# Forgetting attention: the projection blocks dealt unevenly over the sixteen steps of a pair of heads

## The diff under test

A table is changed: how many projection blocks each step gets. The sum over sixteen steps stays 72. Against the table before, by step of the pair: one block fewer in steps 0, 1, 9, 11 and 13, one more in steps 4, 6, 7, 14 and 15. The order of the blocks and everything else is as before.

```diff
-FOX_FILL = [4, 5] * 32 + [8] * 3
+FOX_FILL = [3, 4, 4, 5, 5, 5, 5, 6, 4, 4, 4, 4, 4, 4, 5, 6] * 4 + [8] * 3
 FOX_FILL_UNITS = list(range(4, 17))
```

## The computation

```python
y = jnp.einsum('bld,de->ble', xn, w_in)         # q|k|v|forget logits | q|k|v of the window branch | two gates
...
c = jnp.cumsum(lf_all, axis=1)                  # lf: log of the forget gate
...
s = jnp.einsum('bqhd,bkhd->bhqk', q_blk, k_all) * scale
bias = jnp.transpose(cq_blk, (0, 2, 1))[:, :, :, None] - c_k
s = jnp.where(mask[None, None], s + bias, -jnp.inf)
p = jax.nn.softmax(s, axis=-1)
o = jnp.einsum('bhqk,bkhd->bqhd', p, v_all)
...
mix = (sigmoid(g_a) * (o_fox @ w_o_fox) + sigmoid(g_b) * (o_swa @ w_o_swa)) @ w_out
h = h + rmsnorm(mix);  h = h + rmsnorm(relu(rmsnorm(h) @ w_up)**2 @ w_down)
```

## Where the time went without the edit

| | |
|---|---|
| time, median of 3 runs (lowest to highest) | 1681.5 us (1680.49 to 1682.11) |
| profiled execution: its time, its span | 1680.76 us, 1679.0 us |
| TensorE matmul busy | 1651.5 us (98%) |
| VectorE busy | 1083.5 us (65%) |
| ScalarE busy | 775.8 us (46%) |
| GpSimd busy | 310.2 us (18%) |
| granted TensorE clock, mean | 0.999 |
| steps of the forgetting attention, 68 to 386 us of the span: TensorE matmul, weight load, ScalarE busy | 313.37, 301.50, 230.42 of 318 us |

### Profiler output for the unedited kernel

How to read it: one execution, slowest core, us unless ns; L and a number is a source line. 1 busy time by engine, 2 the same in 40 slices (tenths; PEclk the granted TensorE clock), 3 DMA queues, 4 the chain that set the end, 5 groups by cost and what they waited for, 6 DMA issues and landing times.

```text
span 1679.0 us, 27411 instructions
## 1 busy us (share of the span) xinstructions
PE 1651.5 (98%) x9540; PEld 1489.3 (89%) x9540; DVE 1083.5 (65%) x2322; ACT 775.8 (46%) x1630; POOL 310.2 (18%) x438
## 2 busy tenths in 40 slices
PE   8999999999999999999999999999999999999998
PEld 8999999999999988989988899888888888888886
DVE  7556666553999744454445597888877667774744
ACT  6477777765777533352233333222222334443521
POOL 1311111115333211124532230000000000000242
PEclk9999999999999999999999999999999999999999
DMA  5221212231222554563443422444432763444641
GB/s 187 77 61 41 79 47 59 67 110 36 74 57 67 163 179 160 160 210 123 147 140 111 134 85 94 131 144 144 144 131 105 258 220 111 132 149 125 192 163 75
DMA packets 164314, 205.34 MB, mean 122 GB/s; under 512 B 16152, under 2 KB 113240, under 8 KB 164208
## 3 DMA queue, kind: packets, MB, share of 16 engines
q1 hardware_dynamic: 164208, 203.97, 38.0%
HBM read 144.85 MB, written 57.28 MB: 120 GB/s over the span
## 4 chain that ended last, share of the span: by engine, by line
PE 80%; DVE 9%; ACT 4%; issue 4%; POOL 2%; DMA 0%; DVEq 0%; ACTq 0%; SPq 0%; POOLq 0%
PE gb L503 8%; PE gb L3173 6%; PE gb L2290 5%; PE sc L3173 5%; PE gb L2825 4%; PE gb L2661 4%; PE sc L2825 4%; PE tp L3173 4%; PE tp L2825 4%; PE tp L798 3%; PE sc L2449 3%; PE tp L2449 3%; PE gb L930 3%; PE gb L931 2%; PE gb L932 2%
## 5 line engine op out<-in xcount | busy, mean ns | idle before, releaser
L930 PE MATMUL gb<-Xh,wh 128*128 128x384 f32 (+1 forms) x504 | 175.9, 349 | 0.0
L489 POOL TENSOR_TENSOR wl<-raw,wh 128x256 fp32r<-128x256 f32 x168 | 125.0, 775 | 264.2 <-ACT wh L474 175.4
L931 PE MATMUL gb<-Xh,wl 128*128 128x384 f32 (+1 forms) x504 | 170.7, 339 | 0.0
L932 PE MATMUL gb<-Xl,wh 128*128 128x384 f32 (+1 forms) x504 | 170.7, 339 | 0.0
L3297 POOL TENSOR_TENSOR wl<-raw,wh 128x1024 fp32r<-128x1024 f32 x2 | 5.3, 2626 | 559.0 <-ACT wh L3288 559.0
L503 PE MATMUL gb<-Xh,wh 128*128 128x384 f32 (+1 forms) x288 | 103.9, 361 | 0.0
L503 PE MATMUL gb<-Xh,wl 128*128 128x384 f32 (+1 forms) x288 | 97.4, 338 | 0.0
L503 PE MATMUL gb<-Xl,wh 128*128 128x384 f32 (+1 forms) x288 | 97.3, 338 | 0.0
L930 PEld LDWEIGHTS gb<-Xh,wh 128*128 128x128 f32 x504 | 95.0, 189 | 0.1
L931 PEld LDWEIGHTS gb<-Xh,wl 128*128 128x128 f32 x504 | 95.0, 188 | 0.0
L932 PEld LDWEIGHTS gb<-Xl,wh 128*128 128x128 f32 x504 | 94.8, 188 | 0.0
(11 more groups left out here) (548 smaller groups left out, 4777.4 us busy)
## 6 DMA issues: line engine op xcount, KB each, us to landing
zr<-u_scr SPq DMA_DIRECT2D x91, 256.0 KB, 3.0
raw<-in_w_in SPq DMA_DIRECT2D x70, 256.0 KB, 3.2
u_scr<-ustore SPq DMA_DIRECT2D x26, 576.0 KB, 3.6
u_scr<-ustore SPq DMA_DIRECT2D x13, 768.0 KB, 3.2
sig_scr<-sig SPq DMA_DIRECT2D x16, 576.0 KB, 3.1
raw<-in_w_up SPq DMA_DIRECT2D x36, 256.0 KB, 4.4
kc<-in_cache_fox_k SPq DMA_DIRECT2D x8, 1024.0 KB, 5.6
vc<-in_cache_fox_v SPq DMA_DIRECT2D x8, 1024.0 KB, 7.6
```

What stands on the lines that cost most here:

```text
L489: nc.gpsimd.tensor_tensor(wl[U.slot][:, q], raw[U.slot][:, q], wh[U.slot][:, q].bitcast(F32), ALU.subtract).then_inc(w_lo if x == 3 else w ...
L930: nc.tensor.matmul(gb[c][:, 0:x1 - x0], wh[U.slot][:, ws], Xh3[:, k, x0:x1], start=(k == 0), stop=False)
L931: nc.tensor.matmul(gb[c][:, 0:x1 - x0], wl[U.slot][:, ws], Xh3[:, k, x0:x1], start=False, stop=False)
L932: last = nc.tensor.matmul(gb[c][:, 0:x1 - x0], wh[U.slot][:, ws], Xl3[:, k, x0:x1], start=False, stop=(k == KT - 1))
```

## Measured

Run time stayed within half a per cent, up by 0.26%.

The changed kernel takes 1685.43 us (median of 14 runs, 1683.29 to 1687.46), the kernel before 1681.15 us (14 runs beside them, 1679.55 to 1682.18): 1.0026 times as long, 95% interval 1.0018 to 1.0033, or 4.3 us slower.

A forecast was written before the change was run, and what follows sets the result against it. TensorE was taken to bound these steps, so only its pauses could be won: nearly 1 us per pair, 3.8 us over four pairs, less 1 us for shortened steps, gives 2.8 us and 1678.7 us, range 1676.0 to 1681.8.

The forecast's parts named there:

- The steps that lose a block ... have little ACT work ...; I set 1 us against it: Steps 0, 1, 9, 11 and 13: little ACT work, though step 13 still splits K and Q; 1 us of loss allowed.
- The forecast's own way to the slower side: Shorter steps 0, 1 and 13 no longer cover turn-to-values latency: 0.5 us each in four pairs, 6 us; 1683.7 us.
- The term of 0.4 us per pair at the copies of V: Before step 5's turns, TensorE pauses while V is copied out; one more block in step 4 covers it, about 0.4 us per pair.
- A quarter of the 4.2 us of waits at the copies of K: Step 6 pause, TensorE's weight loads behind ACT's K copies: a quarter won through ACT's lag made good, 0.25 us per pair.
- Half of the 2.4 us of waits behind VectorE's score reduction: TensorE's weight loads behind VectorE's score reduction, 2.4 us over four pairs: perhaps half won, 0.3 us per pair.

## Looking back

### Why the prediction was wrong

It forecast 1678.7 us, 2.8 us faster, as the sum of 3.8 us of pauses filled and 1 us lost in the shortened steps. The chip gave 1685.43 against 1681.15 us, 4.3 us slower. In what follows a block is three matmuls of the input projection, 0.525 us of TensorE's time, and a turn is a transpose of probabilities. In steps 2 to 4 of the sixteen steps of a pair of heads ACT (ScalarE) also copies the transposed V out of PSUM, in steps 5 to 7 K. Losses and gains are measured between marks, the start of the last score matmul of each step, less the blocks in between.

**The main cause: steps 0, 1 and 9 of each pair of heads lost blocks that hid waits, most of them waits for the two PSUM banks of the turns.** In steps 1 and 9 the last 128 query rows of a head are transposed in three rounds through two banks, so round three needs the bank of round one, and the next step's first round that of round two. VectorE frees the second bank only after its score reduction, which itself waits for round three. In the profile after, that way takes 1.51 us (round three at 191.06, next round at 192.57 us); three blocks covered it (1.70 us from round three to the next round before), two don't. Step 9 lost 0.55 us in each pair, 2.2 us in all, and steps 0 and 1 together 0.9 us, 3.7 us in all. Of the 3.7 the first pair's 0.95 us are not these banks: there the pipeline starts, and TensorE's first turns wait until GpSimd has zeroed the end of a buffer, which it does at 78.5 us of the span in both kernels; TensorE now comes 1.1 us earlier.

Five runs show it. With VectorE's low part of round two put ahead of the reduction, and the new table kept, the kernel took 1681.90 us, 3.5 us less than the changed kernel, while the same edit with the old table gave nothing (1680.36 against 1680.70 us). With the block of step 9 alone put back it took 1683.26 us, 2.56 us over the kernel before measured beside it, where the changed kernel was 4.28 us over its own. The old table with steps 1 and 9 alone shortened took 1682.90 us, 1.7 us more than before; its trace had 0.39 us of new pause in step 1 and 0.54 us in step 9 of the second pair, and 0.53 us won back at the copies of V, where one of the two blocks had gone. No end of a projection unit (24 blocks) moved in that run, so the one that the change moves in each pair, from step 1 to step 2, is not what costs. Step 0 alone, its block moved to step 2, cost no time (1680.93 us): its trace had 0.52 us of new pause too, but the pause at the copies of V went in exchange. In the changed kernel that pause was already filled by the block of step 4, so step 0's loss counts in full.

**"The steps that lose a block ... have little ACT work ...; I set 1 us against it": the step that failed.** The prediction looked at how busy ACT is in a step, not at which wait ends last there. Steps 1 and 9 have little ACT work, but the third round and VectorE's order put a latency there that TensorE can only cover with work of its own. The profile before showed almost no wait of this kind (0.2 us in all of TensorE's matmuls for VectorE's low parts of turns, 0.5 us in its weight loads), but the blocks were what kept it at nothing. The loss was 3.7 + 2.2 = 5.9 us where 1 us had been set.

**The forecast's own way to the slower side was nearly what happened.** It said 0.5 us of new pause at each of steps 0, 1 and 13 in four pairs, 6 us, because the shorter steps no longer cover the latency from the turns to the product with the values. That blocks cover a latency behind the turns is right, and 5.9 us of pauses came. But the wait is mainly that of the next turns for a bank, of which the values' later start is only a part (0.19 of the 0.55 us in step 9), and the steps are 0, 1 and 9. That the sums lie so close is in part luck. Its time, 1683.7 us, was 1.7 us short of the measured one, because it still counted the full gain. Step 13 may be as sensitive: with steps 11 and 13 shortened and step 14 not lengthened, the run that gave steps 0, 1 and 9 their blocks back shows +0.53 us from step 14 to 15, and the change itself, which lengthens step 14, +0.02 us. No run shortened step 13 alone.

**The term of 0.4 us per pair at the copies of V: right.** The pause before the turns of step 5 went; the stretch gained 0.53 us in three pairs and 0.22 us in the first, 1.8 us in all, where 1.6 us had been forecast. But it is not the block of step 4 that matters. In pairs two to four the way from the mark of step 2 to that of step 5 took 12.84 to 12.88 us in every run, with 12, 13 or 14 blocks in it: 14 after the change and in the two runs that put a block into step 2, 13 before, 12 in the run that took one block each from steps 2 and 3. There TensorE is paced by the other two engines, and one block more, in step 2 or in step 4, is free; one less wins nothing.

**A quarter of the 4.2 us of waits at the copies of K, counted as won: nothing.** The turns of step 6 start at 172.12 us, when ACT's copy of K (171.47, 0.60 us long) is through; the prediction itself saw that blocks ahead of the K transposes only delay both, and still counted 1 us. **Half of the 2.4 us of waits behind VectorE's score reduction, counted as won: nothing either.** That wait is 2.5 us after; it lies in the scores of step 15. Step 14 got a block, but VectorE's low parts in that step start 0.55 us later than before (2.00 us after the step's mark in the second pair, 1.45 before), which is as much as the block is long, and from step 14 to 15 the marks differ by 0.02 us. That the block lost in step 13 is what made VectorE later is a reading, fitting the 0.53 us above; no run lengthened step 14 alone.

So of 3.8 us of gain 1.8 came, and of the loss 5.9 us instead of 1: 4.1 us by the marks, 4.0 us at the end of the stage, 4.3 us in the timed runs.

**What the sums of busy time show of it.** Matmul busy time is 98% of the span in both profiles; the share of weight loads went from 89% to 88%. In the steps of the forgetting attention, followed to their end in each profile (68 to 386 us before, 68 to 390 us after), the same 2075 matmuls were busy 313.37 us before and 315.29 us after: they look longer, and hide part of the pauses. The same 2074 weight loads were busy 301.50 and 301.28 us. So in a stretch that is 4 us longer the share of the matmuls fell from 98.5% to 97.9% and that of the weight loads from 94.8% to 93.6%. The Trainium skill, "Perfetto Trace Analysis", section "Identifying the Most-Contended Engine", says that matmul busy share is not a good measure of how close TensorE is to its roofline, and names MFU (the arithmetic done as a share of the peak) and the weight loads' busy share instead. This case agrees, though by little: the weight loads' share showed twice the fall.

### What to carry to other kernels

A wait that a profile doesn't show may be hidden by exactly the work that one means to move. Before taking filler work from a step, look for the longest way from what TensorE hands over there to the buffer that it needs next, here two banks for three rounds of transposes and a reduction in between, and count whether what is left covers it. Where filler is only there to cover, mend the order that makes the wait first: putting one instruction of VectorE ahead of another, in two of sixteen steps, made the same table 3.5 us cheaper.

### What the runs showed that was not expected

A matmul of 384 columns is shown 0.34 us long, but the next starts 0.175 us later, so a pause of 0.36 us in TensorE's starts shows as 0.20 us of idle time, and by the same sum one under some 0.16 us would not show at all. The list of waits gave TensorE 1.5 us of matmul waits for VectorE's low parts, where the distances between the last score matmuls of the steps show 5.0 us lost to them (5.9 less the 0.95 at the first pair's start). Distances between the same instruction of successive steps, less the work in between, gave the sizes to some 0.05 us, and they added up: 0.52 us for step 0 and 0.39 us for step 1, each shortened in a run without the other, against 0.91 us for both.
